# Fillers in two waits of the routing, gate exponentials ahead of the second half of the gather, and earlier opening signals in a two-layer encoder trunk

**Trace summary.** The page is one execution under the profiler, slowest core; times in us unless marked ns, Lnnn a source line. Parts: engine busy times, 40 slices in busy tenths (PEclk is TensorE's granted clock), DMA queues, the critical chain, the costliest instruction groups (busy, mean ns, idle before and its releaser), DMA issues.

```text
span 1420.6 us, 21169 instructions
## 1 busy us (share of the span) xinstructions
PE 1400.2 (99%) x7842; PEld 1215.4 (86%) x7842; DVE 1141.1 (80%) x992; ACT 935.5 (66%) x813; POOL 35.2 (2%) x56
## 2 busy tenths in 40 slices
PE   8999999999999999999999999999999999999997
PEld 7899999999888888888888888888888888888886
DVE  7776665556767888898898889888889888888987
ACT  6554333335456777777777777777777777777775
POOL 4000000000001000000000000000000000000000
PEclk9999999999999999999999999999999999999999
DMA  9335544454424999999999999999999999999993
GB/s 362 146 119 178 178 176 172 165 173 148 149 88 178 358 380 366 391 366 377 342 363 373 369 394 370 376 337 376 373 367 397 368 342 368 372 368 386 371 378 124
DMA packets 61329, 425.52 MB, mean 300 GB/s; under 512 B 7360, under 2 KB 7360, under 8 KB 10816
## 3 DMA queue, kind: packets, MB, share of 16 engines
q1 hardware_dynamic: 59968, 419.59, 77.5%
q0 software_dynamic: 1280, 4.72, 1.5%
HBM read 418.51 MB, written 5.77 MB: 299 GB/s over the span
## 4 chain that ended last, share of the span: by engine, by line
PE 93%; DVE 3%; ACT 2%; issue 1%; DMA 1%; SPq 0%; DVEq 0%; ACTq 0%
PE bank L517 29%; PE bank L519 29%; PE bank L518 29%; PE bank L910 2%; PE bank L841 1%; ACT w_hi L967 1%; DVE w_lo L1301 1%; PE bank L696 1%; DMA raw<-w_mix 1%; PE bank L679 1%; PE bank L668 0%; ACT prob L1008 0%; PE bank L848 0%; DVE xn_lo L1307 0%; PE bank L786 0%
## 5 line engine op out<-in xcount | busy, mean ns | idle before, releaser
L1301 DVE TENSOR_TENSOR w_lo<-raw,w_hi 128x2048 fp32r<-128x2048 f32 x394 | 896.6, 2290 | 188.0 <-ACT w_hi L967 187.6
L967 ACT ACTIVATE w_hi<-raw 128x2048 fp32r<-128x2048 f32 x394 | 753.7, 1915 | 147.4 <-PE bank L519 145.9
L517 PE MATMUL bank<-w_hi,xg_hi 128*128 128x512 f32 x896 | 354.6, 396 | 1.7 <-DVE w_lo L1301 1.3
L519 PE MATMUL bank<-w_hi,xg_lo 128*128 128x512 f32 x896 | 349.4, 390 | 0.0
L518 PE MATMUL bank<-w_lo,xg_hi 128*128 128x512 f32 x896 | 348.7, 389 | 0.0
L519 PEld LDWEIGHTS bank<-w_hi,xg_lo 128*128 128x128 f32 x896 | 168.1, 188 | 36.1
L517 PEld LDWEIGHTS bank<-w_hi,xg_hi 128*128 128x128 f32 x896 | 168.3, 188 | 35.4 <-DVE w_lo L1301 1.8
L518 PEld LDWEIGHTS bank<-w_lo,xg_hi 128*128 128x128 f32 x896 | 168.5, 188 | 33.4
L517 PE MATMUL bank<-xn_hi,w_hi 128*128 128x272 f32 (+1 forms) x608 | 178.4, 293 | 1.0 <-DVE w_lo L1485 0.4
L517 PE MATMUL bank<-w_hi,ht_hi 128*128 128x512 f32 x448 | 176.3, 393 | 0.0
L519 PE MATMUL bank<-xn_hi,w_lo 128*128 128x272 f32 (+1 forms) x608 | 175.7, 289 | 0.0
(11 more groups left out here) (201 smaller groups left out, 1199.6 us busy)
## 6 DMA issues: line engine op xcount, KB each, us to landing
raw<-w_moe SPq DMA_DIRECT2D x336, 1024.0 KB, 7.3
raw<-w_ffn SPq DMA_DIRECT2D x42, 1024.0 KB, 4.7
raw<-w_mix SPq DMA_DIRECT2D x16, 1024.0 KB, 5.5
h_t<-x_t SPq DMA_DIRECT2D x4, 272.0 KB, 4.6
raw<-w_mix SPq DMA_DIRECT2D x4, 256.0 KB, 5.5
raw<-w_mix SPq DMA_DIRECT2D x2, 512.0 KB, 7.8
acc<-h_tok POOLq DMA_DIRECT2D x1, 1024.0 KB, 10.9
h_tok<-acc SPq DMA_DIRECT2D x1, 1024.0 KB, 8.8
```

The costliest lines, as they stand in the source:

```text
L517: pe.matmul(o, a_hi, b_hi, start=start, stop=False)
L519: return pe.matmul(o, a_lo, b_hi, start=False, stop=stop)
L967: act.activation(w_hi[:, g % SPLIT, :], raw[:, g % RAW, :], ACT.Copy).then_inc(hi_ready, 1)
L1301: dve.tensor_tensor(w_lo[:, g % SPLIT, :], raw[:, g % RAW, :], w_hi[:, g % SPLIT, :].bitcast(F32), ALU.subtract).then_inc(lo_ready, 1)
```

**Timings so far.**

| What | us |
|---|---|
| median of 3 runs | 1424.45 |
| lowest and highest | 1424.36, 1425.02 |
| profiled execution, its own time | 1422.41 |
| span of the profiled execution | 1420.6 |
| TensorE products busy in the span | 1400.2 (99%) |
| VectorE busy | 1141.1 (80%) |
| ScalarE busy | 935.5 (66%) |

**Reference program.**

```python
for layer in range(DEPTH):
    xn = rmsnorm(h, norm_mix_g[layer])
    proj = xn @ w_in[layer]                      # q, k, v, pooling channels
    a = chunk_window_attention(q, k, v, attn_sinks[layer])
    p = multiscale_pool(u, pool_w[layer], pool_scale[layer])
    h = h + jnp.concatenate([a, p], axis=-1) @ w_out[layer]
    xn = rmsnorm(h, norm_ffn_g[layer])
    f = swiglu(xn, ...) if layer % 2 == 0 else moe_swiglu(xn, ...)
    h = h + f
return rmsnorm(h[:, N_META:], final_norm_g)

def moe_swiglu(x, w_router, w_gate, w_up, w_down):
    logits = (x @ w_router).astype(jnp.float32)
    top_vals, top_idx = lax.top_k(logits, TOP_K)          # TOP_K = 2, 8 experts
    gates = jax.nn.softmax(top_vals, axis=-1)
    gate_full = jnp.sum(jax.nn.one_hot(top_idx, N_EXPERTS) * gates[..., None], axis=1)
    y = jnp.zeros_like(x)
    for e in range(N_EXPERTS):
        y = y + gate_full[:, e:e + 1] * swiglu(x, w_gate[e], w_up[e], w_down[e])   # width 3584
    return y
```

**Change tried.** On TensorE, two filler products of `ones` and `mask` (272 columns, into PSUM bank 7, read by nobody) are put ahead of the wait for `chosen`, behind a wait for the last residual add, which frees the bank; two more stand behind the totals, ahead of the waits of the gather. On ScalarE, the signals `e_silu_ready` and `y_ready` are given behind the slot norms; then come the two gate exponentials; then the evictions of the second half of the gather, and the split of the third weight block.

```diff
@@ -821,6 +821,8 @@
                 m = pe.matmul(bank[:, 2, t:t + 1], n_tok[:, 0, t * P:(t + 1) * P], ones[:, 0:1],
                               start=True, stop=True)
             m.then_inc(tok_total_psum, 1)
+            pe.wait_ge(out_added, 2 * KT)
+            keep_clock(7, 2)
             pe.wait_ge(route_step, CHOSEN)
             pe.matmul(bank[:, 4, 0:16], before[:], chosen[:].rearrange("p t e -> p (t e)"), start=True, stop=True)
             pe.matmul(bank[:, 4, 8:16], ones[:], chosen[:, 0, :], start=False, stop=True,
@@ -1182,16 +1185,16 @@
             gathered_high(0, 0)
             gathered_high(0, 1)
             slot_norms(0, FILL[2])
-            gathered_high(0, 2)
-            gathered_high(0, 3)
             act.nop().then_inc(e_silu_ready, 1)
             act.nop().then_inc(y_ready, 2)
-            split(MOE + 2)
             act.wait_ge(route_step, GAP)
             act.wait_ge(tok_rstd_ready, 1)
             for t in range(NT):
                 act.activation(e2[:, t:t + 1], gap[:, t:t + 1], ACT.Exp,
                                scale=rstd2[:, t:t + 1]).then_inc(gap_exp_ready, 1)
+            gathered_high(0, 2)
+            gathered_high(0, 3)
+            split(MOE + 2)
             act.activation(warm[:, 3:4], eps[:], ACT.Silu)
             act.wait_ge(route_step, ROUTED)
             end = act.value_load(rounds[0:1, 0:1], min_val=EXPERTS // 2, max_val=EXPERTS)
```

**Effect.** The kernel needs nearly the same time, 0.23% less.

The changed kernel takes 1421.2 us (median of 16 executions, 1420.86 to 1423.98); the kernel before, timed beside it, 1425.07 us (16 executions, 1422.54 to 1428.2). The ratio is 0.9977, 95% interval 0.9971 to 0.9984: a gain of 3.3 us of 1425.07, by the interval 2.3 to 4.1 us.

What follows compares the result with a forecast made beforehand. The prediction took one chain between the last routing product and the first expert products, across TensorE, ScalarE and VectorE, to set the end. Clock 1.65 us plus order 0.3 us gave 1.95 us, so 1422.5 us, range 1420.8 to 1424.4 us.

Steps and rivals of the forecast that it cites:

- the side that was given 0.20: Whole kernel: faster by over 0.2%, chance 0.20, beside 0.76 for within 0.2% and 0.04 for slower by over 0.2%.
- clock term: TensorE in the routing tail: clock holds with fillers, saving 1.5 us on the gather's first half, about 0.15 on slot norms.
- term for the order: ScalarE in the routing tail: Exp table load and exponentials move into a wait for the gather; about 0.3 us gained.
- the fourth copy: VectorE's fourth rest copy, behind the gate arithmetic, sets the gain; its start was put at 450.6 us instead of 452.52 us.
- The same order at half clock: ScalarE's new order with the gather at half clock: would shorten the chain by about 0.6 us.
- The fillers fit into the waits: TensorE's idle stretches of 0.75 and 1.02 us: two fillers last 0.82 us, so at most 0.1 us of delay.
- The earlier signals: Start of the expert loop: first expert products could start some 2 us earlier, then wait for third and fourth rest copies.
- What the tail gives back: Routing tail to the end: TensorE is busy after 455 us, so what the chain gives back should reach the end whole.
- The way to a slower end: Clock falls all the same, filler pairs take 1.63 us each, delay the gather 1.7 us against 0.6 gained: 1425.6 us.

**Why the prediction held in its range and fell short in size.**

The main cause of the outcome: TensorE's clock no longer falls in the routing tail. In each of four traces of the kernel before, the granted clock was 0.50 for a stretch in it; in the two traces with both pairs of fillers it was 1.00 throughout. With the four fillers alone the kernel took 1420.98 us against 1425.01 us, ratio 0.9973 (0.9963 to 0.9982), as much as the whole change (0.9977, 0.9971 to 0.9984); with ScalarE's new order alone the ratio was 0.9999 (0.999 to 1.0008). Over whole executions the mean clock was 0.998 or 0.999 in 23 of 25 with both pairs; the other two, at 0.997, took 1423.9 and 1424.0 us, so it isn't shown that the fillers hold the clock every time.

- **Forecast 1422.5 us, a gain of 1.95 us or 0.14%, with 0.76 on a change within 0.2%; measured 1421.2 us, a gain of 0.23% (0.16 to 0.29%).** The direction and the range (1420.8 to 1424.4 us) hold. The size falls short, and the side that was given 0.20, faster by over 0.2%, is the likelier one by the measurement, whose interval reaches to both sides of that line. That the sum came as near as it did is in part luck: its clock term was too small and its term for the order too large.
- **The term that was mis-sized is the clock: 1.65 us, read from one trace in which the low stretch lasted 3.4 us.** For that trace it is about right: the distance from the copy of the logits to the fourth rest copy of the expert weights was 18.05 us there and 16.46 us with the fillers alone, 1.6 us less. But in four traces of the kernel before the distance was 18.05, 17.94, 20.38 and 20.47 us. In the longer two the clock stayed low for about 10 us, and the second half of the gather took 3.64 us instead of 2.01 us. Against these the fillers gain 3.9 and 4.0 us, and against the mean of the four 2.75 us, which lies in the measured interval of 2.3 to 4.1 us; four traces are few for a mean. The sign was there before: the profiled execution took 1422.41 us, and the three timed ones at hand 1424.36 us and more.
- **The term for ScalarE's order, 0.3 us on top of the fillers, was not there: 16.46 us with the fillers alone, 16.47 us with both parts, one trace of each.** The reason was named and then priced too low: VectorE does the gates between the third and the fourth rest copy, and behind the gates it also reads the number of rounds and enters the loop. From the end of the third copy (450.36 us) to the start of the fourth (452.59 us) it is 2.23 us, of which 1.05 us come after the last copy of the gates. The forecast had the fourth copy 16.1 us after the logits copy, where it came at 16.47 us.
- **The same order at half clock, forecast at 0.6 us:** with the order alone one trace with a long low stretch had a distance from the logits copy to the fourth rest copy of 19.79 us, against 20.38 and 20.47 us in the kernel before. That fits 0.6 us, but the times (0.9999) don't resolve it, so it stays unproved.
- **The fillers fit into the waits, forecast with at most 0.1 us of delay: right.** On the chain the gather started 3.77 us after the logits copy, both before and after.
- **The earlier signals start the first expert products some 2 us earlier, and these then wait: right in size and in the wait, wrong in the cause.** They came 8.45 us after the logits copy (444.57 - 436.12) instead of 10.62 us (445.09 - 434.47), and TensorE then waited 0.2 and 1.5 us for the third and fourth rest copies. But with the fillers alone they came at 9.02 us (444.71 - 435.69): 1.6 of the 2.2 us are the faster gather's and 0.6 us are left for the signals, which the distance of 16.47 against 16.46 us shows to be worth nothing.
- **What the tail gives back reaches the end whole: right.** From the fourth rest copy to the end of the span it was 968.1 us in the traces of the kernel before, of the changed kernel and of the fillers alone.
- **The way to a slower end, fillers at half clock that delay the gather by 1.7 us, is real but needs the clock to be down already.** With the second pair alone, behind a bare first wait, the gather came 1.87 us later on the chain than before (5.64 against 3.77 us after the logits copy). The ratio was 0.9991 (0.9982 to 1.0001), a gain that the times no longer tell from none. In the two traces with both pairs it didn't occur.

On the table load that the new order moved: the Trainium skill, "ScalarE: Activation LUTs", section "What ACT_TABLE_LOAD costs", has 1283 ns for the load and about 1380 ns for a drain, 2.66 us for a switch. The trace agrees on the load (1.28 us). It shows no drain of that size here: in the kernel before, ScalarE's copy ended at 447.38 us on the chain, the load began at 447.40 us, and the first exponential at 448.69 us, 1.31 us later.

**What to carry to other kernels.**

A stretch at a low TensorE clock differs from one execution to the next; size it from several traces, or set the profiled execution's own time and mean clock against the timed ones, before its price enters a sum. When short waits in a chain of small products cost the clock, fill them from the first one on: fillers behind a bare first wait met a clock that had already fallen, ran at half speed and delayed the gather that they were to help. Before moving work off one engine's chain, add up the chain of the engine that takes over, with its scalar reads and loop entry.

**What the runs showed of the hardware.**

The length of the low stretch was not expected. After the same waits (0.75 us, then 0.93 or 1.02 us) the granted clock stayed at half (1.2 of 2.4 GHz) for 3.4 us in two traces of the unchanged kernel and for 10.2 us in two others, although TensorE worked without a gap through the whole gather. In the short ones it fell 0.3 and 0.2 us after the gather had begun (at 438.5 and 439.2 us), in the long ones 0.7 and 1.05 us before it began, early in the second wait or as that began (at 437.5 and 438.5 us). What decides where it falls, and how long it then stays low, is open. With the second wait filled and the first one bare it lasted 6.8 us (436.4 to 443.2 us). The Trainium skill, "TensorE: Matmul & The Clock Gate", section "What's actually happening", says that the clock is at half or at full rate, nothing between, and that the number of products at half rate differs from run to run of the same kernel. The traces agree with both: windows inside a stretch show 0.50 or 1.00, and of the gather's 32 products 14 ran at half rate in one trace of the unchanged kernel, all 32 in another.

The start differs from one execution to the next too: the copy of the logits lay between 434.47 and 436.12 us in eight traces. Between the two traces at the ends of that range, 1.61 of the 1.65 us are there by TensorE's first product behind the split of the first large weight blocks (15.29 and 16.90 us). A difference of that size between two spans says nothing of a change behind it.
